# Projection stage of a hybrid decoder step: sample rows first, gates in threes, key and value columns in turn

## Chip, cores and metric

The kernel runs on one core of a Trainium2 chip. The metric is the device time of one execution in microseconds; the number to predict is the median of several runs. Engines are named PE (TensorE), DVE (VectorE), ACT (ScalarE), POOL (GpSimd) and SP (SyncE).

## What is computed

One layer of a decoder on 1040 prompt rows (16 meta tokens and 1024 prompt tokens) and 8 sample rows, each of 1024 channels. All rows are layer-normed and projected to 3584 columns; a stick-breaking attention, a gated linear recurrence (HGRN2) and an expert mixer follow. Cut to what the change touches:

```python
xp = layer_norm(concatenate([meta, x_prompt]), emb_ln_g, emb_ln_b)
xs = layer_norm(x_sample, emb_ln_g, emb_ln_b)
q_sb, k_sb, v_sb, q_hg, f_hg, i_hg, g_hg = in_proj(x, w_in)     # 7 x 512 columns
# gates of the recurrence, all rows
log_f = log(lb + (1 - lb) * sigmoid(f)); k = (1 - lb) * sigmoid(-f); q = silu(q) * HG_SCALE
# sample row s: attention over its 4096 cached positions, gathered by page_table
z = q . k * scale + bias
after = reverse_cumsum(softplus(z)) - softplus(z)
o = sum(exp(log_sigmoid(z) - after) * v)
# sample row s: one step of the recurrence
S_new = f * S + k (x) v ; o = q . S_new
```

## The kernel before, in words

Three stages run one after the other, with a barrier between them: `project_and_decode` (the one that the diff touches), `hgrn_steps` (the recurrence of the prompt) and `stream` (attention of the prompt and the experts). Data between them goes through scratch tensors in HBM.

**Rows and weights.** The 1048 rows are padded to 9 blocks of 128; block 8 holds the last 16 prompt rows, the 8 sample rows and zeros. `embed(b)` (L707) norms a block in place in one of three buffers `x`; SP stores it to `xn` and loads the next block into the buffer (`load_x`, L267) when PE has turned the block and the store has landed. PE's `turn(b)` (L572) transposes the block to PSUM, ACT's `turned(b)` (L442) copies it into `xnT`, which keeps all rows. POOL sets the buffer of block 8 to zero ahead of its load (L414 to L416), and gathers only behind that. The weights come in 14 groups of 256 columns, in the order of `COL_ORDER`, three in flight (`load_w`, L282).

**Units.** All projection work is a list `units` (L146 to L159), which PE and ACT both walk in order: `turned` (queries of the prompt, columns on the partitions, 384 rows each), `sample` (queries of the 8 sample rows), `f` and `q` (gates, 338 or 372 rows each), `rows` (128 rows by 256 columns: the values of the recurrence `I_HG`, then `K_SB`, `V_SB`, `G_HG`). PE's `project(n)` (L584) fills one of four PSUM tiles, ACT's `projected(n)` (L467) empties it, into a staging buffer that is stored when a group is complete. `needs[n]` says up to which block the rows have to be turned before a unit. A unit of key columns is turned once more for the prompt attention (`turn_keys`, L610; `turned_keys`, L522), and the turned keys are stored from a buffer in the memory of x, so ACT waits for the first group's store before it turns the second (L530).

**Gates.** A pair of heads has six items m (two heads, three windows of rows). ACT makes the sigmoids (L487, L500), DVE f (`gate`, L758), ACT its logarithm (L455), DVE the running sums (`decay_sums`, L768), ACT the exponentials (L462, L464), DVE the factors (`factors`, L792), and SP stores them (`store_factors`, L297). The factors of item m lie in one of two buffers, so DVE waits at L778 for the store of item m-2. DVE does this in nine slots a pair (`gate_slot`, L810).

**Sample attention.** POOL gathers the cached keys and values of a sample row, 4 tiles of 128 x 4096 words each, into a ring of 5 tiles (`gather`, L419), in the order k0, k1, v0, k2, v1, k3, and so on. A tile goes out when the tile five places before it is used up. DVE multiplies each key tile with the query and sums (`products`, L851: L858 and L861). The loop over sample rows s on DVE (L936 to L949) is: `logits(s)`, products (s+1, 0), `suffix_sums(s)`, which waits for ACT's `logs(s)`, products (s+1, 1), `exponents(s)`, which waits for PE's `sum_after(s)`, products (s+1, 2), `output(s-1)`, products (s+1, 3). ACT's `exps(s)` makes the weights, PE's `values(s)` (L632) multiplies them with the value tiles and frees these; it waits for `output(s-1)`.

**What sets the order.** Tables written by hand. `AFTER_AT` and `VALUES_AT` say behind which unit PE does `sum_after(s)` and `values(s)`; ACT does `logs(s)` three units and `exps(s)` two units ahead of these (L564 to L567). `SLOTS_AT` says behind which products (number 4s+g) DVE does which gate slots. `STATE_AT`, `LOAD_S_AT`, `STORE_S_AT` and `NEW_ROWS_AT` place the recurrence step of the sample rows (`state`, L837, `state_products`, L656, `state_outputs`, L669); DVE has its first two steps in the last round (L933). `LOAD_W_AT`, `LOAD_Q_AT`, `STORE_F_AT` and `STORE_O_AT` order SP's transfers. The places are counted in units; `unit_at(t)` finds one by the running sum of `weight`.

SP's program starts with the loads of blocks 0, 1 and 2, the norm's gain and shift, and two weight groups (L319 to L325); then for each block its store and the load of the block three further on (L338 to L342), then the third weight group and the walk over the units. The queries of the sample rows are loaded (`load_q(0)`, `load_q(1)`) when all units of the query columns are over (L347 to L350).

Of the kernel before, what the change touches and what calls it, by code (L numbers as in the profile page):

```python
# [97 lines left out]
def suffix_matrices(nc, pool, incl, strict):  # L98
# [17 lines left out]
             K_SB, K_SB + W_COLS, V_SB, V_SB + W_COLS, G_HG, G_HG + W_COLS)  # L116
# [17 lines left out]
def project_and_decode(nc, io, scr):  # L134
# [25 lines left out]
    needs = [3 * u[3] + 2 if u[0] == "turned" else NB - 1 for u in units]  # L160
# [17 lines left out]
    STORE_S_AT = {unit_at(t + 4): b for b, t in enumerate(state_at)}  # L178
    LOAD_S_AT = {unit_at(t): b for b, t in enumerate((90, 91.2, 92.4, 93.6, 99, 102.2, 106.5, 108.5))}
    NEW_ROWS_AT = unit_at(91)  # L180
    SLOTS_AT = {n + 8 * p: (p, slots) for p in range(2) for n, slots in ((4, (0, 1, 2)), (5, (3, 4)), (6, (5, 6)), (7, (7, 8)))}
# [3 lines left out]
    STORE_O_AT = {unit_at(begins[n] + 15): s for n, s in VALUES_AT.items() if begins[n] + 15 < begins[-1]}  # L185
# [3 lines left out]
    with ExitStack() as ctx:  # L189
# [59 lines left out]
        q_ready, factors_ready, factors_stored = sem("q_ready"), sem("factors_ready"), sem("factors_stored")  # L249
# [15 lines left out]
        def _(sp):  # L265

            def load_x(b):  # L267
                u = b % XR
                if b >= XR:
                    sp.wait_ge(xn_turned, b - XR + 1)  # L270
                    sp.wait_ge(xn_stored[u], 16 * (b // XR))
# [25 lines left out]
            def store_factors(m):  # L297
# [3 lines left out]
                sp.dma_start(scr["factors"][h, :, c0:c0 + n], x_all[:, (m % 2) * 56 * CHUNK:(m % 2) * 56 * CHUNK + n]).then_inc(factors_stored, 16)  # L301
# [36 lines left out]
            for b in range(NB):  # L338
                sp.wait_ge(xn_ready, b + 1)
                sp.dma_start(xn_scr[b * P:(b + 1) * P, :], x[b % XR][:, :]).then_inc(xn_stored[b % XR], 16)  # L340
                if b + XR < NB:
                    load_x(b + XR)  # L342
# [95 lines left out]
        def _(act):  # L438
# [115 lines left out]
            for n in range(len(units)):  # L554
# [11 lines left out]
                if n + 2 in VALUES_AT:  # L566
                    exps(VALUES_AT[n + 2])  # L567

# [1661 lines left out]
```

## Time and profile before

| | us |
|---|---|
| median of 3 runs | 4585.95 |
| lowest, highest | 4583.18, 4591.31 |
| profiled execution | 4577.73 |
| its span in the trace | 4576.0 |
| PE busy in the span | 2986.4 |
| DVE busy | 2940.7 |
| POOL busy | 2360.7 |
| ACT busy | 859.3 |

The profile is of one execution; its times are microseconds from the start of the span. A timeline row gives start, duration, engine, line, operation, output and inputs, shape and count, and in brackets how long the engine was idle before it and what ended that. PEld is the loading of weights into PE, which runs beside its products; an engine's name with a q is its sequencer, which issues transfers and semaphores. A row of busy time by stretch gives the length of the stretch, the busy time of PE, PEld, DVE, ACT and POOL with the number of instructions, then the granted PE clock as a share of full speed, the busy share of the DMA engines and GB/s. The profile's names start with `pd_` for the first stage and `hs_` for the second.

### The profile page before, as it was taken

Reading aid. Unit: us, or ns where it says so; the run is one execution under the profiler, and the core shown is the slowest. Engines: PE = TensorE matmul, PEld = TensorE weight load, DVE = VectorE, ACT = ScalarE, POOL = GpSimd, SP = SyncE. Lnnn points to the kernel's source line nnn. Section 1 sums busy time; section 2 is a strip of 40 time slices with the busy share of each in tenths; the row PEclk is TensorE's granted clock in tenths of the full one; section 3 lists DMA queues with packets and bytes.
Section 4 is the critical chain, followed back from the end, with each engine's and each line's share of the span. In section 5 each row is a group of like instructions: output and inputs, shape, how many; then the busy total and the mean of one; then the engine's idle time right before and its main releaser. Section 6 shows DMA issues by size and latency. Waiting matters only on the chain.

```text
span 4576.0 us, 44076 instructions
## 1 busy us (share of the span) xinstructions
PE 2986.4 (65%) x12880; PEld 1633.3 (36%) x12880; DVE 2940.7 (64%) x7334; ACT 859.3 (19%) x1868; POOL 2360.7 (52%) x2200
## 2 busy tenths in 40 slices
PE   6665568798578477887467877875665753344434
PEld 3343456565354144343124443441233321111111
DVE  5575664122357756877776577777677775777775
ACT  1234111111223112333111133331111110000000
POOL 0100110000035756677676667777677776677776
PEclk9887789756575787877778867776777776677666
DMA  6364785312268989888999998999899999899998
GB/s 235 123 264 186 285 328 210 91 48 66 89 232 296 363 320 345 315 321 335 361 335 368 349 355 328 351 342 375 330 382 402 407 400 350 313 408 402 379 407 347
DMA packets 432909, 1389.10 MB, mean 304 GB/s; under 512 B 67174, under 2 KB 135014, under 8 KB 420382
## 3 DMA queue, kind: packets, MB, share of 16 engines
q0 software_dynamic: 306432, 1216.48, 69.3%
q1 hardware_dynamic: 102094, 144.95, 9.3%
q10 hardware_dynamic: 24144, 24.86, 1.5%
q8 instruction: 104, 1.70, 0.1%
q14 instruction: 135, 1.11, 0.1%
HBM read 1333.57 MB, written 56.86 MB: 304 GB/s over the span
## 4 chain that ended last, share of the span: by engine, by line
PE 22%; POOL 15%; DVE 14%; DMA 9%; issue 9%; DVEq 2%; ACT 2%; SPq 1%; ACTq 1%; PEld 0%; POOLq 0%; PEldq 0%
POOL st_rows L1461 15%; DMA st_rows<-in_peer_u,st_expert 6%; PE st_ps_q L1746 4%; PE st_ps_y L1797 4%; DVE st_rows L2022 3%; PE st_ps_m L1670 3%; PE st_ps_s L1782 2%; PE st_ps_q L1717 2%; PE st_ps_m L1694 2%; PE st_ps_m L1723 1%; PE st_ps_t L1703 1%; DMA st_rows<-in_peer_v,st_expert_v 1%; DMA st_gate<-scr_proj 1%; PE st_ps_s L1761 1%; DVE st_diag L1985 1%
## 5 line engine op out<-in xcount | busy, mean ns | idle before, releaser
L1461 POOL DMA_INDIRECT st_rows<-in_peer_u,st_expert x1024 | 1154.7, 1128 | 514.1 <-issue 311.4
L1461 POOL DMA_INDIRECT st_rows<-in_peer_v,st_expert_v x1024 | 1096.5, 1071 | 620.6 <-issue 289.5
L2022 DVE CUSTOM_DVE_ANT_0 st_rows<-st_rows,st_h 128x1024 f32<-128x1024 f32 x1024 | 1226.9, 1223 | 252.5 <-DMA st_rows<-in_peer_u,st_expert 230.9
L1797 PE MATMUL st_ps_y<-st_rows,st_diag 128*32 128x512 f32 x4096 | 895.5, 746 | 211.4 <-DMA st_rows<-in_peer_v,st_expert_v 116.7
L1782 PE MATMUL st_ps_s<-st_weight,st_pick_tokens 128*128 128x16 f32 x512 | 114.2, 362 | 612.3 <-DVEq L2080 612.3
L1797 PEld LDWEIGHTS st_ps_y<-st_rows,st_diag 128*32 128x32 f32 x4096 | 194.5, 130 | 859.4 <-DMA st_rows<-in_peer_v,st_expert_v 432.4
L1782 PEld LDWEIGHTS st_ps_s<-st_weight,st_pick_tokens 128*128 128x128 f32 x512 | 107.3, 310 | 619.6 <-DVEq L2080 619.6
L600 PE MATMUL pd_ps<-pd_w,pd_xnT 128*128 128x256 f32 x1152 | 278.4, 402 | 35.6 <-ACTq L501 25.2
L600 PEld LDWEIGHTS pd_ps<-pd_w,pd_xnT 128*128 128x128 f32 x1152 | 230.4, 203 | 80.7 <-issue 47.3
L1746 PE MATMUL st_ps_q<-st_shared 128*128 128x128 f32 (+3 forms) x1024 | 250.3, 407 | 10.1 <-issue 7.0
L1966 DVE TENSOR_TENSOR st_spread<-st_ps_s,st_own_slot 128x64 f32<-128x64 f32 x128 | 28.7, 224 | 332.3 <-PE st_ps_s L1774 205.2
L858 DVE TENSOR_TENSOR pd_kv<-pd_kv,pd_q_now 128x4096 f32<-128x4096 f32 x32 | 141.5, 4422 | 129.9 <-DMA pd_q_now<-scr_proj 66.4
L1694 PE MATMUL st_ps_m<-st_shared,st_incl 128*128 128x256 f32 (+5 forms) x352 | 159.0, 546 | 89.6 <-DVE st_shared L2055 47.8
L1746 PEld LDWEIGHTS st_ps_q<-st_shared 128*128 128x128 f32 x1024 | 187.1, 206 | 75.5 <-issue 27.3
L425 POOL DMA_INDIRECT pd_kv<-in_cache_k,pd_rows x32 | 45.1, 1411 | 286.3 <-DVE pd_z L861 205.3
L425 POOL DMA_INDIRECT pd_kv<-in_cache_v,pd_rows x32 | 31.1, 971 | 307.7 <-DVE pd_z L861 302.6
L1717 PE MATMUL st_ps_q<-st_shared 64*128 64x256 f32 (+5 forms) x352 | 164.6, 567 | 22.2 <-DMA st_shared<-scr_proj 16.1
L1585 ACT ACTIVATE st_soft<-st_best,st_neg_best 128x16 f32<-128x16 f32 x64 | 19.7, 307 | 811.0 <-DVEq L1935 796.0
L1703 PEld LDWEIGHTS st_ps_t<-st_shared 128*128 128x128 f32 (+1 forms) x704 | 141.0, 260 | 58.1 <-ACT st_shared L1580 24.1
L1570 ACT ACTIVATE st_shared<-st_ps_q,st_sb_bias 128x256 f32<-128x256 f32 (+5 forms) x176 | 82.5, 471 | 383.0 <-PE st_ps_q L1717 383.0
L604 PE MATMUL pd_ps<-pd_xnT,pd_w 128*128 128x338 f32 (+1 forms) x384 | 122.3, 481 | 49.0 <-ACTq L489 48.1
L1591 ACT ACTIVATE st_act_in<-st_act_in 128x16 f32<-128x16 f32 x64 | 13.8, 216 | 743.8 <-DVEq L2035 743.5
(313 smaller groups left out, 4465.3 us busy)
## 6 DMA issues: line engine op xcount, KB each, us to landing
st_shared<-in_w_pq_heads SPq DMA_DIRECT2D x32, 1024.0 KB, 8.2
st_rows<-in_peer_u,st_expert POOLq DMA_INDIRECT x1024, 7.4
st_rows<-in_peer_v,st_expert_v POOLq DMA_INDIRECT x1024, 7.6
pd_w<-in_w_in SPq DMA_DIRECT2D x14, 1024.0 KB, 13.2
scr_proj<-pd_stage ACTq DMA_DIRECT2D x8, 1152.0 KB, 18.0
hs_step<-scr_factors SPq DMA_DIRECT2D x40, 208.0 KB
scr_score<-st_sc_out ACTq DMA_DIRECT2D x64, 130.0 KB
st_sc<-scr_score SPq DMA_DIRECT2D x64, 130.0 KB, 6.2
```

Of the source, the lines that this page charges most:

```text
L600: ins = nc.tensor.matmul(ps[n % NPS][:, 0:W], xnT[:, c, a * P:(a + 1) * P], w[i % 3][:, c, :], start=(c == 0), stop=(c == DC - 1))
L604: ins = nc.tensor.matmul(ps[n % NPS][:, 0:nt], w[i % 3][:, c, a * P:(a + 1) * P], xnT[:, c, t0:t0 + nt], start=(c == 0), stop=(c == DC - 1))
L858: nc.vector.tensor_tensor(t.rearrange("p (k n) -> p k n", k=RUN), t.rearrange("p (k n) -> p k n", k=RUN), q_now[s % 2][:, :].unsqueeze(1). ...
L1461: pool.indirect_dma_start(rows[n % R][:, :], None, src, bass.IndirectOffsetOnAxis(ap=idx, axis=0)).then_inc(row_loaded[n % R], 16)
L1670: ins = nc.tensor.matmul(ps_m[:, n * 512:(n + 1) * 512], mT[:, c, :], w_out[:, c, n * 512:(n + 1) * 512], start=(c == 0), stop=(c == DC - 1))
L1694: nc.tensor.matmul(ps_m[0:nk, s * 512 + lo:s * 512 + W], incl[0:nk, 0:nk], soft_t[T % 4][0:nk, lo:W], start=(kb == top), stop=True, skip_g ...
L1703: ins = nc.tensor.matmul(ps_t[:, SEEN_AT * s + q * SB_DIM:SEEN_AT * s + (q + 1) * SB_DIM], wt_t[T % 3][0:nk, q * P:(q + 1) * P], v_t[pc % ...
L1717: nc.tensor.matmul(ps_q[T % 2][0:nk, lo:W], kT_t[pc % 2][d0:d0 + SB_DIM, c0:c0 + nk], qT_t[pc % 2][d0:d0 + SB_DIM, lo:W], start=True, stop ...
L1746: ins = nc.tensor.matmul(ps_q[p][:, 0:N], w_pq[q % 2][:, p, c, :], hT[:, c, 0:N], start=(c == 0), stop=(c == DC - 1))
L1782: ins = nc.tensor.matmul(ps_s[:, SPREAD + j * K:SPREAD + (j + 1) * K], pick_tokens[:, j, :], weight[k % 2][:, :], start=True, stop=True)
L1797: ins = nc.tensor.matmul(ps_y[j * QUAD:(j + 1) * QUAD, c * 512:(c + 1) * 512], diag[k % 2][:, QS * j + q, :], rows[n % R][:, c * 512:(c + ...
L2022: nc.vector.tensor_tensor_reduce(out=rows[n % R][:, :], in0=rows[n % R][:, :], in1=hb, scale=1.0, scalar=0.0, op0=ALU.mult, op1=ALU.add, a ...
```

## The change

Nothing is computed in another way; the order and the places change.

- Block 8, with the sample rows, is normed, stored and turned first, in buffer 0; its zeros are POOL's first instruction. The two `sample` units stand at the head of the list, ACT stores the queries as soon as they are there, and SP loads the first two behind the store of the fourth block, followed by the third weight group. The third block's load now comes behind the first two weight groups, and the row numbers and lower bounds are computed behind the second block instead of the third.
- The first `turned` units now need block 8 and blocks 0 to 2 (before: blocks 0 to 2), as `order` is 8, 0, 1, ...
- DVE's first four products run through the same helper as the others, and the lower bounds are completed ahead of the fourth, which the slots 0 to 2 of the first pair follow. The slots are in threes behind products 3, 4 and 5 and behind 11, 12 and 13 (before: 3, 2, 2, 2 behind 4 to 7 and 12 to 15).
- `sum_after` and `values` have new places, `exps` is one unit ahead of `values` instead of two, and all eight state steps of DVE come behind the loop. The places of the state's transfers and of the output stores move with them.
- The column groups are K, V, K, V instead of K, K, V, V.
- The semaphore of the factor stores becomes one for each of the two buffers and one for `decay`.

```diff
 COL_ORDER = (Q_SB, Q_SB + W_COLS, F_HG, Q_HG, I_HG, F_HG + W_COLS, Q_HG + W_COLS, I_HG + W_COLS,
-             K_SB, K_SB + W_COLS, V_SB, V_SB + W_COLS, G_HG, G_HG + W_COLS)
+             K_SB, V_SB, K_SB + W_COLS, V_SB + W_COLS, G_HG, G_HG + W_COLS)
...
-    units = []
+    order = (NB - 1, *range(NB - 1))
+    units = [("sample", 0, 0, 0), ("sample", 1, 0, 0)]
...
-            units += [("turned", i, c, r) for r in range(3) for c in range(2)] + [("sample", i, 0, 0)]
+            units += [("turned", i, c, r) for r in range(3) for c in range(2)]
...
-    needs = [3 * u[3] + 2 if u[0] == "turned" else NB - 1 for u in units]
+    needs = [{"sample": 0, "turned": min(3 * u[3] + 3, NB - 1)}.get(u[0], NB - 1) for u in units]
...
-    AFTER_AT = {first_of[f_groups[0]] + 8: 0, first_of[f_groups[0]] + 19: 1, first_of[f_groups[1]] + 8: 2}
-    VALUES_AT = {first_of[f_groups[0]] + 16: 0, first_of[f_groups[1]] + 3: 1, first_of[f_groups[1]] + 16: 2}
-    for s, t in enumerate((63, 72, 81, 91, 100), 3):
+    f0, f1 = (first_of[i] for i in f_groups)
+    AFTER_AT = {f0 + 11: 0, f1 - 1: 1, f1 + 12: 2}
+    VALUES_AT = {f0 + 16: 0, f1 + 1: 1}
+    for s, t in enumerate((72.5, 80.8, 89, 97.2, 102), 3):
         AFTER_AT[unit_at(t)] = s
-        VALUES_AT[unit_at(t + 5)] = s
-    state_at = (94.2, 97.5, 102, 104, 106, 108, 110, 112)
+    for s, t in enumerate((68.2, 76, 84.3, 92.5, 100.7, 104.8), 2):
+        VALUES_AT[unit_at(t)] = s
+    STORE_O_AT = {unit_at(t): s for s, t in enumerate((47.5, 69, 77, 86, 94, 102, 107))}
+    state_at = [106 + 2 * b for b in range(NS)]
...
-    SLOTS_AT = {n + 8 * p: (p, slots) for p in range(2) for n, slots in ((4, (0, 1, 2)), (5, (3, 4)), (6, (5, 6)), (7, (7, 8)))}
+    SLOTS_AT = {n + 8 * p: (p, slots) for p in range(2) for n, slots in ((3, (0, 1, 2)), (4, (3, 4, 5)), (5, (6, 7, 8)))}
...
+            load_x(1)
             load_x(0)
...
-            load_x(1)
-            load_x(2)
             load_w(0)
             load_w(1)
+            load_x(2)
...
-            for b in range(NB):
-                sp.wait_ge(xn_ready, b + 1)
...
-            load_w(2)
+            for p, b in enumerate(order):
+                sp.wait_ge(xn_ready, p + 1)
...
+                if p == 3:
+                    sp.wait_ge(q_stored, 16)
+                    load_q(0)
+                    load_q(1)
+                    load_w(2)
...
+            nc.gpsimd.memset(x[0], 0.0).then_inc(pad_ready, 1)
             nc.gpsimd.memset(zero, 0.0).then_inc(zero_ready, 1)
...
-            pool.wait_ge(xn_turned, NB - XR)
-            pool.wait_ge(xn_stored[(NB - 1) % XR], 16 * (NB // XR - 1))
-            nc.gpsimd.memset(x[(NB - 1) % XR][:, :], 0.0).then_inc(pad_ready, 1)
...
-                if n + 2 in VALUES_AT:
-                    exps(VALUES_AT[n + 2])
+                if n + 1 in VALUES_AT:
+                    exps(VALUES_AT[n + 1])
...
-                if b == 2:
+                if b == 1:
                     find_rows()
                     lower_bounds()
-            for g in range(GROUPS):
-                products(0, g)
-            lower_bounds_normed()
...
-                if s == NS - 1 and g >= 2:
-                    state(g - 2)
-
+
+            for g in range(GROUPS):
+                if g == GROUPS - 1:
+                    lower_bounds_normed()
+                next_products(0, g)
...
-            for b in range(2, NS):
+            for b in range(NS):
                 state(b)
```

## Rows read from the trace of the kernel before

**Rows 1.** Busy time by stretch, first stage (us; DMA share, GB/s last).

```profile
0.00:875.00 875.00, 574.70 (x2544) 397.48 (x2544) 471.26 (x563) 172.91 (x286) 81.95 (x86) 0.85 0.58 222
```

**Rows 2.** Timeline of all engines where the first stage ends and the second begins.

```profile
848.70 1.03 PE L676 MATMUL pd_ps_t<-pd_x,pd_gates 128*8 128x128 f32 x8
...
874.64 0.20 POOL L92 MEMSET hs_ident<- 128x128 f32 x1 [143.27 <-POOLq L49]
```

**Rows 3.** Timeline of DVE, from the last norming to the first products.

```profile
71.12 1.28 DVE L717 SCALAR_TENSOR_TENSOR pd_x<-pd_x,pd_rstd,pd_gates 128x1024 f32<-128x1024 f32 x1
...
78.92 1.28 DVE L717 SCALAR_TENSOR_TENSOR pd_x<-pd_x,pd_rstd,pd_gates 128x1024 f32<-128x1024 f32 x1
146.60 4.42 DVE L858 TENSOR_TENSOR pd_kv<-pd_kv,pd_q_now 128x4096 f32<-128x4096 f32 x1 [66.40 <-DMA pd_q_now<-scr_proj]
...
155.44 4.41 DVE L858 TENSOR_TENSOR pd_kv<-pd_kv,pd_q_now 128x4096 f32<-128x4096 f32 x1
```

**Rows 4.** Timeline of PE, end of the projection of queries.

```profile
130.50 3.62 PE L597 MATMUL pd_ps<-pd_w,pd_xnT 128*8 128x256 f32 x16
134.38 27.97 PE L604 MATMUL pd_ps<-pd_xnT,pd_w 128*128 128x338 f32 x96 [0.26 <-issue]
```

**Rows 5.** Timeline of POOL, ahead of the first gather.

```profile
60.19 0.95 POOL L416 MEMSET pd_x<- 128x1024 f32 x1 [54.48 <-DMA scr_xn<-pd_x]
```

**Rows 6.** DMA queues and issues, 55 to 100 us.

```profile
q0 software_dynamic: 720, 10.49, 56.8%
...
scr_xn<-pd_x SPq DMA_DIRECT2D x4, 512.0 KB, 10.5
```

**Rows 7.** DMA issues, 5 to 40 us.

```profile
scr_xn<-pd_x SPq DMA_DIRECT2D x3, 512.0 KB, 3.9
```

**Rows 8.** Busy time by stretch between the logits rows of DVE.

```profile
146.60:291.70 145.10, 81.37 (x300) 51.83 (x299) 107.59 (x110) 48.56 (x66) 22.99 (x11) 0.78 0.41 146
291.70:469.30 177.60, 99.89 (x376) 65.09 (x376) 116.28 (x125) 53.47 (x73) 13.49 (x14) 0.79 0.62 241
469.30:738.40 269.10, 182.85 (x962) 131.92 (x963) 171.65 (x109) 36.50 (x77) 34.02 (x35) 0.84 0.79 314
738.40:850.00 111.60, 108.86 (x571) 87.40 (x570) 17.88 (x49) 13.37 (x31) 0.00 (x0) 1.00 0.26 91
```

**Rows 9.** Waits of DVE, 146.6 to 291.7 us (total, times, longest).

```profile
DVE pd_x L785 <- DMA scr_factors<-pd_x: 19.6, 4, 8.3
DVE pd_soft L876 <- ACT pd_ez L543: 10.1, 1, 10.1
```

**Rows 10.** Waits of DVE, 291.7 to 469.3 us.

```profile
DVE pd_soft L876 <- ACT pd_ez L543: 18.3, 1, 18.3
DVE pd_kv L858 <- DMA pd_kv<-in_cache_k,pd_rows: 12.4, 2, 8.2
```

**Rows 11.** Waits of DVE, 469.3 to 738.4 us.

```profile
DVE pd_kv L858 <- DMA pd_kv<-in_cache_k,pd_rows: 49.4, 5, 19.3
DVE pd_soft L876 <- ACT pd_ez L543: 19.1, 1, 19.1
```

**Rows 12.** Busy time by stretch, two rounds of one sample row each.

```profile
536.00:587.00 51.00, 43.54 (x226) 32.86 (x222) 41.61 (x24) 9.77 (x21) 7.67 (x8) 0.93 0.93 378
587.00:644.00 57.00, 24.67 (x111) 19.65 (x104) 41.69 (x24) 5.64 (x13) 7.66 (x8) 0.76 0.89 360
```

**Rows 13.** Timeline of DVE, waiting for the logarithm of the last sample row.

```profile
741.43 0.42 DVE L876 TENSOR_TENSOR pd_soft<-pd_ez,pd_z 128x256 f32<-128x256 f32 x1 [2.25 <-ACT pd_ez L543]
```

**Rows 14.** Timeline of PE, value products, state products and last projections.

```profile
721.00 7.06 PE L642 MATMUL pd_ps_o<-pd_kv,pd_wt 128*8 128x512 f32 x64 [0.26 <-issue]
...
798.07 1.15 PE L666 MATMUL pd_ps_t<-pd_gates,pd_x 8*128 8x128 f32 x8
...
800.43 7.15 PE L600 MATMUL pd_ps<-pd_w,pd_xnT 128*128 128x256 f32 x32 [0.23 <-issue]
...
817.27 31.32 PE L600 MATMUL pd_ps<-pd_w,pd_xnT 128*128 128x256 f32 x144 [0.26 <-issue]
```

More of the change, by code:

```diff
@@ L184, in project_and_decode @@
     LOAD_Q_AT = {n: s + 2 for n, s in AFTER_AT.items() if s + 2 < NS}
-    STORE_O_AT = {unit_at(begins[n] + 15): s for n, s in VALUES_AT.items() if begins[n] + 15 < begins[-1]}
     STORE_F_AT = {n + 3: item_of(n) for n, u in enumerate(units) if u[0] == "q"}
@@ L248, in project_and_decode @@
         sig_ready, f_ready, f_log, sums_of_f, exps_ready = (sem(n) for n in ("sig_ready", "f_ready", "f_log", "sums_of_f", "exps_ready"))
-        q_ready, factors_ready, factors_stored = sem("q_ready"), sem("factors_ready"), sem("factors_stored")
+        factors_ready, factors_stored, decay_stored = sem("factors_ready"), [sem(f"factors_stored{j}") for j in range(2)], sem("decay_stored")
         k_turned, k_read, own_ready, kv_ready = (sem(n) for n in ("k_turned", "k_read", "own_ready", "kv_ready"))
@@ L265, in _, with load_x @@
         def _(sp):
[L267 to L271, printed above, removed]
+            def load_x(p):
+                u, b = p % XR, order[p]
+                if p >= XR:
+                    sp.wait_ge(xn_turned, p - XR + 1)
+                    sp.wait_ge(xn_stored[u], 16 * (p // XR))
                 if b == 0:
@@ L300, in store_factors @@
                 c0, n = r * WIN_CHUNKS * 4 * CHUNK, WINDOWS[r][1] // CHUNK * 4 * CHUNK
-                sp.dma_start(scr["factors"][h, :, c0:c0 + n], x_all[:, (m % 2) * 56 * CHUNK:(m % 2) * 56 * CHUNK + n]).then_inc(factors_stored, 16)
+                sp.dma_start(scr["factors"][h, :, c0:c0 + n], x_all[:, (m % 2) * 56 * CHUNK:(m % 2) * 56 * CHUNK + n]).then_inc(factors_stored[m % 2], 16)
             def load_state(b):
@@ L382, in _ @@
             sp.wait_ge(kT_stored, 32)
-            sp.wait_ge(factors_stored, 16 * (ITEMS + 1))
+            for j in range(2):
+                sp.wait_ge(factors_stored[j], 16 * (ITEMS // 2))
+            sp.wait_ge(decay_stored, 16)
             sp.wait_ge(o_s_stored, 16)
@@ L440, in _, with turned @@
             flat = lambda t: t[:, :, :, :].rearrange("p g h k -> p (g h k)")
-            def turned(b):
+            def turned(p):
+                b = order[p]
                 for h in range(2):
-                    act.wait_ge(t_ready[h], b + 1)
+                    act.wait_ge(t_ready[h], p + 1)
                     nc.scalar.copy(xnT[:, 4 * h:4 * h + 4, b * P:(b + 1) * P],
@@ L506, in projected @@
                     nc.scalar.copy(q_rows[:, i * W:(i + 1) * W], ps[n % NPS][0:NS, 0:W]).then_inc(ps_used, 1)
+                    if i == 1:
+                        act.drain()
+                        act.dma_start(proj[SAMPLE0:SAMPLE0 + NS, Q_SB:Q_SB + SB_WIDTH], q_rows[:, :]).then_inc(q_stored, 16)
                 else:
@@ L513, in projected @@
                     c0 = COL_ORDER[i]
-                    if kind == "sample":
+                    if kind == "turned":
                         act.dma_start(scr["qT"][2 * i:2 * i + 2].rearrange("c p t -> p c t"),
                                       stage[j][:, :, :].rearrange("p b c -> p (b c)").rearrange("p (c t) -> p c t", c=2)).then_inc(stage_stored[j], 16)
-                        if i == 1:
-                            act.dma_start(proj[SAMPLE0:SAMPLE0 + NS, Q_SB:Q_SB + SB_WIDTH], q_rows[:, :]).then_inc(q_stored, 16)
                     else:
@@ L527, in turned_keys @@
                 if m == 0:
-                    act.wait_ge(factors_stored, 16 * ITEMS)
+                    for j in range(2):
+                        act.wait_ge(factors_stored[j], 16 * (ITEMS // 2))
                 if m == NB:
```

28 lines of the change are left out of this document (12 added, 16 removed).

## The prediction

> **What bounds the kernel now.** I read the busy time of the first stage, then the timeline around its end, then the waits of VectorE (DVE) between its own landmarks, then the DMA views. The change touches the first stage alone, which lasts until 874.64 us [rows 2]; the other 3701 us of the 4576.0 us span are the same instructions. In the stage no engine is full: PE is busy 575 of 875 us, DVE 471 [rows 1]. So the stage is a chain of waits, and its end is PE's: from 738.4 to 850 PE is busy 109 of 112 us [rows 8], and its last product at 848.70 starts the closing transfers [rows 2]. What counts is how early PE may start that full stretch. It starts when DVE has the logits of the last sample row, because PE's value products of the last two rows wait for them. I therefore follow DVE from landmark to landmark: first products 146.6, logits of rows 1, 3 and 7 at 291.7, 469.3 and 738.4, PE's end 849.7.
>
> **Part A, the start.** DVE ends the norming of block 8 at 80.2 and stands still for 66.40 us, until the queries of the sample rows are projected, stored and loaded [rows 3]. After the change the samples are normed and projected first, so the queries are on their way before DVE is done. Then three of the four products of row 0 follow at once; one takes 8.84 us, from the distance of two starts [rows 3], so they run from 80 to 107 in what was idle time. The fourth is put behind the lower bounds, which need an exponential that ScalarE (ACT) makes only after its last unit of queries. So the new wait is on PE: its gates begin at 134.38 now; the two sample units, 3.62 us and a 0.26 gap each behind the queries [rows 4], go to the idle front, and the gates begin about 7.5 us earlier, at 126.9. ACT's exponential and the small steps take 2 us, so the fourth product begins at 128.9.
>
> Against this stands a collision. POOL sat 54.48 us ahead of a memset [rows 5] and gathered only behind it, from 61.1. With the memset moved to the front, the five open gathers, 10.49 MB, go out at about 27 us, as soon as the row numbers are there. In such a burst a store of a normed block takes 10.5 us [rows 6], against 3.9 us without one [rows 7]. A buffer of x must be stored and loaded again while two other blocks are normed, 2 x 7.8 = 15.6 us [rows 3]; 10.5 for the store and, as an estimate, as much for the load are 21, so a reload inside the burst is 5.4 us late. PE waits for the last block before it can end the queries, so this goes through. The ends are 0 (the slack holds) and 16 (three reloads late). I take one, as 10.49 MB at 378 GB/s [rows 12] last 28 us, hardly more than one reload. Part A: 128.9 + 5.4 - 146.6 = **-12.3 us**. The memset itself, 0.95 us [rows 5], is now POOL's first work and hidden behind the load of x, which DVE waits for anyway. The queries' loads and one weight load now sit between x loads in SP's queue, behind a wait for the stored queries; these were stored about 10 us before SP comes there, so that wait is free, and the weights behind it are the first rival.
>
> **Part B, to the logits of row 1** (145.1 us, 107.6 busy [rows 8]). Three products have left, 3 x 8.84 = 26.5 us. The wait of 10.1 us for ACT's logarithm [rows 9] also goes: it arises because that logarithm stands behind six units of gates, of which ACT had passed two when DVE came to the step that asks for it; now six gate slots precede that step. The nine slots come after three products instead of four, but hold the same steps. The stores of factors that DVE waits on, 19.6 us in four waits [rows 9], stay; two of four stand beside a gather now as before. Waits for ACT's logarithm of the gates grow a little, since three slots in a row outrun PE's units of 4.66 us (27.97 for six [rows 4]), by some 5 us, and the factor waits shrink by about as much. Part B: **-36.6 us**.
>
> **Part C, to the logits of row 3** (177.6 us). The wait of 18.3 us for the logarithm goes for the same reason. The wait for gathered keys, 12.4 in two [rows 10], grows to about 19: each round's first key tile can only be gathered when the last product of the round before has freed its slot, and with the gates elsewhere little is left to cover that. Part C: -18.3 + 6.8 = **-11.5 us**. The ends are -23 (factor stores free of the gathers) and 0 (both factor stores that fall into a burst take 10 us more).
>
> **Part D, rows 3 to 7** (269.1 us, 171.7 busy [rows 8]). These are four rounds. The key waits are 49.4 us in five, one of 19.3, and 19.1 go to the logarithm [rows 11]; what is left of the idle time, 28.9 us, is small gaps, about 6, and 23 around the two state steps. These steps now come behind the loop, with about 5 us of their work; the 19.1 and the 23 go. That one is PE reaching the value products of a row too late, so their tiles free no slot; the new places put each value product behind DVE's third product, and PE is there in time: its round has nine units (31.3), 7.5 and 0.7 [rows 14], 40 of 52 us. Four waits of about 9 stay. Sum: 171.7 - 5 + 36 + 6 of small gaps = 208.7, a round of 52.2. The undisturbed rounds bear this out: one took 51 us with PE busy 43.5, the next 57 [rows 12]. Part D: **-60.4 us**. Key columns no longer follow key columns, so ACT does not wait for the store of turned keys; but that wait lay within these rounds and is no further gain.
>
> By the Trainium skill (DMA: Bandwidth & Descriptors, Specifications) a core gets about 358 GB/s from HBM; the round of 51 us moved 378 GB/s [rows 12], 19.3 MB, so the trace is past it. By that figure, as an estimate, each round would last 53.9 us and the four together 7 us more.
>
> **Part E, the end** (111.3 us). From the logits of row 7: ACT has the logarithm ahead of the exponentials of row 6, because their units lie next to each other, so PE waits for both: the logarithm is 2.25 + 0.4 us as now [rows 13], the exponentials about 2 more. Then value products 7.5, one unit 3.5 and the sums 0.7, three units 10.4, value products 7.5; a group is 7.06 us plus a 0.44 gap, nine units take 31.3 [rows 14]. Eighteen units are left, 62.1, and eight pairs of state products, 2.4 each from 798.07 to 800.43 [rows 14], 19, and the last 1. In all 116.5, **+5.2 us**. The eight states cost PE the same as before; DVE's part of them hides behind two units each. One store of outputs of the last sample row now follows the big output copies; it adds its landing, **+2.5 us**.
>
> **Sum**: -12.3 - 36.6 - 11.5 - 60.4 + 5.2 + 2.5 = -113.1 us. The profiled execution took 4577.73 us (span 4576.0), so 4465. The median of the runs shown, 4585.95, is 8 us above it; against that the forecast is **4473 us**. The four waits whose size I bounded move it by about 20 to either side.
>
> **Rivals.** First, the DMA queues eat part of it (**0.18**). The weights issued in the midst of the x loads hold back the two x loads behind them, and the first norming ends 16 rather than 5.4 us late, +10.6; and all four rounds take 57 us, as the second of [rows 12] did, +19. That is -83: 4503. For it: a DMA share of 0.93 in a round. Against: the burst is nearly over when the weights go out. By the Trainium skill (DMA: Bandwidth & Descriptors, Queues, rings and completion order) an engine takes turns between queues by packets; the gathers' packets are 14.6 KB here (10.49 MB in 720 [rows 6]), those of the weights 1 KB, so in a burst the weights would get a sixteenth and take some 40 us. By that rule the norming, not the rounds, would lose up to 25 us.
>
> Second, the long key wait comes back under another name (**0.12**): PE is late at one value product of each round, since it also waits there for DVE's output step. A round then takes 67 us, as from 469.3 to 536 [rows 8, 12]; 4 x 15 = 60 more, -53: 4533.
>
> Third, **slower** (**0.03**): the same lateness feeds itself. A late value product delays the gather of keys, this the products, these the sums that PE waits for nine units later, so a round grows rather than settles. It decides from 28 us a round (113.1 / 4). The round from 644 to 738.4 [rows 8, 12] lasted 43 us more than the one of 51; four such make +172, that is 4586 + 59 = 4645. Against: most of that round's loss was the logarithm and state steps, which leave the loop.
>
> Fourth, no effect (**0.03**): the stage ends by something that the moves don't touch, such as the stores that close it. PE's full last 110 us speak against it.
>
> **Numbers.** The forecast has 0.64 with 4450 to 4495 as its own range. A measurement of this kernel can tell about 0.2% (9 us) from no change. Taking in the first rival and the bounds, the range is 4447 to 4512; it leaves out the second rival and the rest, 0.2. Faster is 0.64 + 0.18 + 0.12 = 0.94, same 0.03, slower 0.03.
>
> **What would show it.** Right: the first product at about 86 us or earlier, three in a row, then a wait of 20 to 30 us for the exponential; gates on PE from about 133; no wait above 3 us for the logarithm before the last row; rounds of 51 to 54 us with one key wait each; logits of row 7 at about 618; PE full from there to 735; the second stage starting at about 762. Wrong: x blocks more than 15 us late, a key wait of 15 us or more in a round, ACT blocking PE, or a second stage or third stage whose length changes by more than 10 us.

## The result, and the profile after

The changed kernel takes 4473.85 us (median of 10 runs, 4459.5 to 4485.69) against 4584.57 of the kernel before on the same chip (10 runs, 4565.53 to 4597.71): ratio 0.976, 95% interval 0.9738 to 0.9781. The forecast was 4473.0. The profiled execution took 4469.15 us, its span is 4467.4.

First the busy time by stretch: the whole first stage, then the stretches that answer to [rows 8] (fourth product of row 0, logits of rows 1, 3 and 7, PE's end).

```profile
0.00:768.44 768.44, 566.08 (x2544) 386.09 (x2544) 471.57 (x563) 175.63 (x288) 79.11 (x85) 0.89 0.66 252
138.52:250.44 111.92, 84.12 (x319) 55.62 (x317) 81.06 (x100) 51.92 (x72) 7.72 (x4) 0.89 0.42 144
250.44:414.69 164.25, 127.47 (x537) 82.28 (x538) 116.31 (x124) 59.05 (x84) 15.84 (x16) 0.88 0.69 267
414.69:619.82 205.13, 151.02 (x776) 110.65 (x776) 166.29 (x92) 31.50 (x67) 30.64 (x32) 0.90 0.95 387
619.82:739.00 119.18, 110.79 (x612) 82.95 (x612) 23.11 (x64) 14.22 (x31) 3.92 (x4) 0.97 0.36 126
```

The work is the same as in [rows 1] (DVE 471.57 against 471.26 us, PE 566.08 against 574.70); the stage is 106.2 us shorter, 768.44 instead of 874.64 [rows 2]. So it is idle time that went. The second stage lasts 253.40 us (256.73 before), the third 3445.6 (3444.6).

| part | predicted | measured |
|---|---|---|
| A, to the fourth product (before: the first) | -12.3 | -8.1 |
| B, to the logits of row 1 | -36.6 | -33.2 |
| C, to the logits of row 3 | -11.5 | -13.3 |
| D, to the logits of row 7 | -60.4 | -64.0 |
| E, to PE's end | +5.2 | +7.8 |
| tail, to the second stage | +2.5 | +4.6 |
| first stage | -113.1 | -106.2 |

DVE's timeline of the start answers to [rows 3]; the number in brackets is the idle time ahead of the row.

```profile
59.58 0.69 DVE L54 BATCH_NORM_STATS2 pd_stats<-pd_x 128x6 f32<-128x512 f32 x1 [9.64 <-DMA pd_x<-in_x_prompt]
77.34 0.69 DVE L54 BATCH_NORM_STATS2 pd_stats<-pd_x 128x6 f32<-128x512 f32 x1 [2.96 <-DMA pd_x<-in_x_prompt]
92.67 4.43 DVE L864 TENSOR_TENSOR pd_kv<-pd_kv,pd_q_now 128x4096 f32<-128x4096 f32 x1 [0.19 <-issue]
101.51 4.42 DVE L864 TENSOR_TENSOR pd_kv<-pd_kv,pd_q_now 128x4096 f32<-128x4096 f32 x1
110.33 4.42 DVE L864 TENSOR_TENSOR pd_kv<-pd_kv,pd_q_now 128x4096 f32<-128x4096 f32 x1
137.73 0.16 DVE L756 TENSOR_TENSOR pd_lb_sum<-pd_lbp 128x4 f32<-128x4 f32 x1 [18.48 <-ACT pd_lbp L566]
```

Norming ends at 92.5 us instead of 80.2, late by two waits for x; then come three products in a row and the wait for the exponential, 18.48 us. POOL's and SP's timelines show why x is late. POOL's first gather goes out early. The store of a normed block issued at 34.73 lets the next load go only at 47.49, and that load ends DVE's first wait at 59.58. The store of 47.87 lets SP go on only at 62.08, so the next block, normed at 49.9, is stored only at 63.88; its buffer's load, of 72.99, ends the second wait at 77.34.

```profile
26.55 1.10 POOL L428 DMA_INDIRECT pd_kv<-in_cache_k,pd_rows  x1 [19.95 <-DVEq L738]
```

```profile
34.73 0.32 SPq L343 DMA_DIRECT2D scr_xn<-pd_x  x1
47.49 0.33 SPq L279 DMA_DIRECT2D pd_x<-in_x_prompt  x1
47.87 0.43 SPq L343 DMA_DIRECT2D scr_xn<-pd_x  x1
62.08 0.33 SPq L279 DMA_DIRECT2D pd_x<-in_x_prompt  x1
...
63.88 0.58 SPq L343 DMA_DIRECT2D scr_xn<-pd_x  x1
72.99 0.33 SPq L279 DMA_DIRECT2D pd_x<-in_x_prompt  x1
```

DVE's waits in the changed kernel, in the order of parts B, C and D (total, times, longest), answer to [rows 9 to 11]:

```profile
DVE pd_x L791 <- DMA scr_factors<-pd_x: 19.6, 4, 8.2
DVE pd_stage L781 <- ACT pd_gates L459: 6.0, 3, 4.7
...
DVE pd_x L791 <- DMA scr_factors<-pd_x: 21.9, 4, 9.5
DVE pd_kv L864 <- DMA pd_kv<-in_cache_k,pd_rows: 11.0, 1, 11.0
...
DVE pd_kv L864 <- DMA pd_kv<-in_cache_k,pd_rows: 32.9, 4, 8.7
```

The three waits for the logarithm of a row (10.1, 18.3 and 19.1 us) are gone, and the five key waits of 49.4 us are four of 32.9. In part D no other wait is left. Its rounds last 51.4, 50.8, 51.1 and 51.8 us.

Timelines of PE and of SP at the end of the stage:

```profile
624.87 8.44 PE L648 MATMUL pd_ps_o<-pd_kv,pd_wt 128*8 128x512 f32 x64 [21.68 <-ACT pd_wt L557]
```

```profile
749.16 0.46 SPq L298 DMA_DIRECT2D scr_o_heads<-pd_o  x1
749.67 0.28 SPq L376 DMA_DIRECT2D scr_o_hg<-pd_gates  x1
760.75 5.04 SPq L381 DMA_DIRECT2D scr_o_sb<-scr_o_heads  x8
768.44 0.34 SPq L996 DMA_DIRECT2D hs_decay<-scr_decay  x1
```

PE waits 21.68 us for the exponentials of row 6. The outputs of row 7 are stored behind the big copies, and the copies that need them go 11 us later.

### The profile page after: what moved, and what is told of

Same layout as the page of the kernel before. It is cut to its first block, busy times and chain, and to the rows that moved or that the text cites. A ratio compares the mean times of both kernels' runs of the same rounds, so it can differ in the third digit from the quotient of the medians.

```text
span 4467.4 us, 44080 instructions
## 1 busy us (share of the span) xinstructions
PE 2984.5 (67%) x12880; PEld 1623.2 (36%) x12880; DVE 2941.6 (66%) x7334; ACT 862.0 (19%) x1870; POOL 2361.9 (53%) x2200
## 4 chain that ended last, share of the span: by engine, by line
PE 22%; POOL 17%; DVE 13%; DMA 10%; issue 10%; DVEq 2%; ACT 2%; SPq 1%; ACTq 1%; PEld 0%; POOLq 0%; PEldq 0%
POOL st_rows L1465 17%; DMA st_rows<-in_peer_u,st_expert 6%; PE st_ps_q L1750 4%; PE st_ps_y L1801 3%; PE st_ps_m L1674 3%; DVE st_rows L2026 3%; PE st_ps_s L1786 2%; PE st_ps_q L1721 2%; PE st_ps_m L1698 2%; PE st_ps_m L1727 2%; PE st_ps_t L1707 1%; DMA st_gate<-scr_proj 1%; DMA st_rows<-in_peer_v,st_expert_v 1%; PE st_ps_s L1765 1%; DVE st_diag L1989 1%
## 5 line engine op out<-in xcount | busy, mean ns | idle before, releaser
L606 PE MATMUL pd_ps<-pd_w,pd_xnT 128*128 128x256 f32 x1152 | 269.2, 393 | 26.8 <-ACT pd_stage L515 15.0
L1707 PEld LDWEIGHTS st_ps_t<-st_shared 128*128 128x128 f32 (+1 forms) x704 | 142.1, 261 | 57.2 <-ACT st_shared L1584 21.6
L1674 PE MATMUL st_ps_m<-st_w_out,st_mT 128*128 128x512 f32 x288 | 147.2, 676 | 6.4 <-ACTq L1510 6.4
L1707 PE MATMUL st_ps_t<-st_shared 128*128 128x64 f32 (+1 forms) x704 | 144.4, 343 | 4.5 <-ACTq L1566 3.0
```

What stands on the lines that cost most here:

```text
L606: ins = nc.tensor.matmul(ps[n % NPS][:, 0:W], xnT[:, c, a * P:(a + 1) * P], w[i % 3][:, c, :], start=(c == 0), stop=(c == DC - 1))
L1674: ins = nc.tensor.matmul(ps_m[:, n * 512:(n + 1) * 512], mT[:, c, :], w_out[:, c, n * 512:(n + 1) * 512], start=(c == 0), stop=(c == DC - 1))
L1707: ins = nc.tensor.matmul(ps_t[:, SEEN_AT * s + q * SB_DIM:SEEN_AT * s + (q + 1) * SB_DIM], wt_t[T % 3][0:nk, q * P:(q + 1) * P], v_t[pc % ...
```

## The experiments

Eleven kernels ran. The start of the second stage says most, since the unchanged stages behind it vary (last section). Before it started at 874.64, changed at 768.44.

| run | median us | ratio to before, 95% | second stage starts | against its base |
|---|---|---|---|---|
| e1, K, K, V, V | 4486.86 | 0.9792 (0.9769 to 0.9815) | 780.27 | +11.8 |
| e2, gathers late | 4455.49 | 0.9715 (0.9691 to 0.9738) | 761.86 | -6.6 |
| e3, exponentials first | 4467.39 | 0.9759 (0.9736 to 0.9782) | 761.25 | -7.2 |
| e4, store early | 4471.79 | 0.9758 (0.9738 to 0.9778) | 765.79 | -2.7 |
| e5, old gates | 4497.6 | 0.9793 (0.9768 to 0.9818) | 791.15 | +22.7 |
| e6, before with new start | 4551.97 | 0.9912 (0.9881 to 0.9943) | 840.70 | -33.9 |
| e7, e2 + e3 + e4 | 4445.11 | 0.9699 (0.9678 to 0.9719) | 747.70 | -20.7 |
| e8, e7 + weights a block later | 4466.65 | 0.9752 (0.9726 to 0.9777) | 769.32 | +21.6 |
| e9, two states in the round | 4486.22 | 0.9789 (0.9763 to 0.9816) | 780.63 | +12.2 |
| e10, old places | 4495.34 | 0.9835 (0.9789 to 0.988) | 799.41 | +31.0 |
| e11, e7 + weights last | 4443.9 | 0.9726 (0.969 to 0.9763) | 748.31 | +0.6 |

The base is the changed kernel, for e6 the one before, for e8 and e11 it is e7.

Each start of the second stage is from one execution. How far one execution can be trusted shows in the kernels that run the same code up to a landmark: the fourth product begins between 138.1 and 141.0 us in the changed kernel, e1, e3, e4, e5, e9 and e10, and at 134.3 in e2 but 129.7 in e7. So differences of 3 to 5 us at the stage's end are not told from chance by this column alone; there the stretch that the edit touches has to be read. The medians are weaker still: of the intervals only those of e6, e7 and e10 are clear of the changed kernel's, 0.9738 to 0.9781, and e2's touches it.

**The order of the column groups**, with the waits for the stores of turned keys that belong to it.

```diff
-             K_SB, V_SB, K_SB + W_COLS, V_SB + W_COLS, G_HG, G_HG + W_COLS)
+             K_SB, K_SB + W_COLS, V_SB, V_SB + W_COLS, G_HG, G_HG + W_COLS)
```

> The changed kernel with the column groups in the old order K, K, V, V. My theory: ScalarE waits some 35 us for the store of the first turned keys, but PE has about 8 us of slack in each round and the round is set by DVE and the key gathers, so the time is 0 to 8 us above that of the changed kernel (4474 to 4482 us). Rival: the wait for the store (40.2 us for ScalarE, 27.3 us for PE in the kernel before) is paid in full again, 27 us or more above the changed kernel (4500 or more).

It costs 11.8 us, more than expected. The waits of this run from 514 to 580 us, and DVE's timeline, show the chain:

```profile
ACT pd_x L537 <- DMA scr_kT<-pd_x: 36.0, 1, 36.0
...
PE pd_ps_t L626 <- ACTq L517: 29.3, 1, 29.3
POOL pd_kv L428 <- PE pd_ps_o L648: 20.9, 4, 18.5
...
DVE pd_kv L864 <- DMA pd_kv<-in_cache_k,pd_rows: 7.9, 1, 7.9
```

```profile
546.35 0.42 DVE L882 TENSOR_TENSOR pd_soft<-pd_ez,pd_z 128x256 f32<-128x256 f32 x1 [14.25 <-ACT pd_ez L549]
```

ACT waits 36.0 us for the store of the first turned keys and PE 29.3 for ACT, so the units ahead of the row's logarithm are late, ACT makes it late, and DVE waits 14.25 us for it. That is what the round is longer by, 65.3 us instead of 51.1. POOL's wait for the value products costs nothing here, since DVE's key wait is 7.9 us as elsewhere. The kernel before has the same chain: ACT waited 40.23 us, until 640.76, and in the round that follows DVE waited 19.1 us for the logarithm [rows 11].

```profile
640.76 0.37 ACT L531 COPY pd_x<-pd_ps_t 128x256 f32<-128x256 f32 x1 [40.23 <-DMA scr_kT<-pd_x]
```

My text had put the store's wait within the rounds and called it no gain.

**The gathers behind the norming.**

```diff
+            pool.wait_ge(xn_turned, 6)
```

> The changed kernel, but POOL waits until six blocks are turned before it gathers the first keys (about 58 us instead of 26.6). Theory: the burst of five gathers is what made two loads of x late (12.6 us of waits on DVE), so these waits vanish, the gates on PE begin at about 127 instead of 136.7 us, and everything after shifts: 8 to 10 us faster than the changed kernel (about 4465). Rival: the x loads are late because of the weights ahead of them in the same queue, or the first keys now arrive too late for the first products: no gain (4474).

DVE ends the norming at 85.4 us instead of 92.5, and its waits for x fall from 12.6 us to one of 4.3. So the burst of gathers made most of the delay. The gates begin 4.2 us earlier and the second stage 6.6, less than the 8 to 10 I expected. The median is 18 us lower; what is more than 6.6 is not explained by this stage (last section).

**The exponentials of row 6 ahead of the logarithm of row 7.** The sums of row 7 go two units later, and the logarithm with them.

```diff
-    for s, t in enumerate((72.5, 80.8, 89, 97.2, 102), 3):
+    for s, t in enumerate((72.5, 80.8, 89, 97.2, 104), 3):
```

> The changed kernel with the sums of the last sample row placed two units later (unit 90), so that ScalarE makes the exponentials of row 6 ahead of the logarithm of row 7. Theory: the 21.7 us that PE waits for these exponentials shrink to about 8 (the last value tile), and the gain is bounded by the value tiles of row 7: 4 to 12 us faster than the changed kernel (about 4467). Rival: that wait is hidden behind the logits of row 7 or the gathers anyway: 0 to 2 us.

PE's timeline: the value products of row 6, which began at 624.87, begin at 610.56, before the logits of row 7 (619.60). From these logits to PE's end it is 112.4 us instead of 119.1, so most of the 7.2 us lies where the edit acts.

```profile
610.56 7.66 PE L648 MATMUL pd_ps_o<-pd_kv,pd_wt 128*8 128x512 f32 x48 [4.26 <-issue]
620.16 1.91 PE L648 MATMUL pd_ps_o<-pd_kv,pd_wt 128*8 128x512 f32 x16 [1.94 <-DMA pd_kv<-in_cache_v,pd_rows]
```

**The last outputs stored ahead of the copies.**

```diff
-    STORE_O_AT = {unit_at(t): s for s, t in enumerate((47.5, 69, 77, 86, 94, 102, 107))}
+    STORE_O_AT = {unit_at(t): s for s, t in enumerate((47.5, 69, 77, 86, 94, 102, 107, 122.5))}
```

> The changed kernel with the store of the last row's heads issued from the table, ahead of the large output copies instead of behind them. Theory: of the 29.5 us between PE's last product and the second stage, the 4.6 us more than before vanish, about 4 us faster (4470), and the stretch is 25 us again. Rival: the end is set by the landing of the large copies, so nothing changes (29 us).

From PE's end to the second stage it is 24.4 us instead of 29.5. SP's timeline shows the last copies directly behind the others:

```profile
732.84 0.29 SPq L298 DMA_DIRECT2D scr_o_heads<-pd_o  x1
...
751.08 0.46 SPq L376 DMA_DIRECT2D scr_o_hg<-pd_gates  x1
751.65 5.03 SPq L381 DMA_DIRECT2D scr_o_sb<-scr_o_heads  x8
765.79 0.33 SPq L996 DMA_DIRECT2D hs_decay<-scr_decay  x1
```

PE itself ended 2.5 us later in this one execution, as its start was late by about that much; the tail's gain is 5.1. The stage's end alone, 2.7 us earlier, would not show it.

**The gates as before**, with the places of rows 0 to 2 that belong to them.

```diff
-    SLOTS_AT = {n + 8 * p: (p, slots) for p in range(2) for n, slots in ((3, (0, 1, 2)), (4, (3, 4, 5)), (5, (6, 7, 8)))}
+    SLOTS_AT = {n + 8 * p: (p, slots) for p in range(2) for n, slots in ((4, (0, 1, 2)), (5, (3, 4)), (6, (5, 6)), (7, (7, 8)))}
```

> The changed kernel with the gate slots in groups of 3, 2, 2, 2 behind products 4 to 7 and 12 to 15 as in the kernel before, and with the old places of the sums and value products of sample rows 0 to 2. Theory (parts B and C): DVE waits for the logarithms of rows 0 and 2 come back, 10 and 18 us, so the time is 20 to 30 us above the changed kernel (about 4500). Rival: the grouping itself costs nothing and the start alone carries the gain of these parts: 0 to 5 us above.

From the fourth product to the logits of row 1 it is 118.8 us (111.9 changed), on to row 3 179.5 (164.3); behind that the rounds are alike. DVE's timeline has the wait for the logarithm of row 0 back, 10.13 us; that of row 2 is 19.9 us:

```profile
176.89 0.42 DVE L882 TENSOR_TENSOR pd_soft<-pd_ez,pd_z 128x256 f32<-128x256 f32 x1 [10.13 <-ACT pd_ez L549]
```

**The start alone.** The kernel before with the new order of blocks, sample units first, the early memset and SP's new order; of the rest of the change it has only the split semaphores.

```diff
-    units = []
+    order = (NB - 1, *range(NB - 1))
+    units = [("sample", 0, 0, 0), ("sample", 1, 0, 0)]
...
-            for g in range(GROUPS):
-                products(0, g)
-            lower_bounds_normed()
+            for g in range(GROUPS):
+                if g == GROUPS - 1:
+                    lower_bounds_normed()
+                next_products(0, g)
```

> The kernel before with the start of the changed one alone: block 8 and the sample queries first, early gathers, first products before the lower bounds; gates, places, state steps and column order as before. Theory: part A (8 us as measured) and the three products (26.5 us) are kept to the end, 30 to 38 us faster than before (about 4550). Rival: later steps are tied to PE's units, so DVE runs into waits there and less than 15 us is left (4570 or more).

It is ahead by 33.4 us at the logits of row 1, by 34.2 at row 3, 33.5 at row 7 and 33.9 at the second stage. So here the gain at the start passed whole through the old order.

**Three repairs together**: the edits of e2, e3 and e4.

> The changed kernel with the edits of three experiments together: gathers held back until six blocks are turned, the sums of row 7 two units later, the last outputs' store ahead of the final copies. My theory: each takes time from a different part of the chain (start, end, tail), so they add: 6.6 + 7.2 + 5.1 = 18.9 us, and the second stage starts at 749.5 (749 to 752) instead of 768.4. Rival: start and end are not independent, since an earlier start shifts DVE against PE's units and the sums of row 7 again come in PE's way; then a part is lost and it starts at 755 or later.

They add within the scatter: the second stage starts at 747.70, 20.7 us earlier than the changed kernel and 1.8 better than the sum. By stretches it is 9.5 us at the logits of row 7, 6.5 from there to PE's end and 4.8 in the tail; the first is more than e2's 6.8, since the start of this execution was 4.6 us earlier than e2's with the same code. Of 4445.11 against 4473.85 us, 29 us, the stage explains 21; what is more lies within the spread of the later stages. This version beats both kernels.

**The weights one block later in SP's queue, then last**, both on top of e7.

```diff
-                if p == 3:
+                if p == 4:
```

> As the kernel before it in this call, and the first queries' loads and the third weight group one block later in SP's queue (behind the store of the fifth block and the load of the eighth). My theory: the one x wait of 4.3 us that is left is these weights' doing, so it shrinks to under 1 us, the norming ends at 81 to 82 us instead of 85.4, and the gates begin 2 to 4 us earlier. Rival one: that wait is the store-and-load time of the buffer itself, so nothing changes (within 1 us). Rival two: the norming ends earlier but PE, at half clock on the queries, is the later one, so the gates move by under 1 us.

It went the other way. SP's waits of this run, 40 to 96 us, and DVE's timeline:

```profile
SPq L274 <- DMA scr_xn<-pd_x: 30.1, 3, 25.5
...
SPq L279 <- PEq L589: 6.4, 1, 6.4
```

```profile
96.49 0.69 DVE L54 BATCH_NORM_STATS2 pd_stats<-pd_x 128x6 f32<-128x512 f32 x1 [23.36 <-DMA pd_x<-in_x_prompt]
```

The weights were issued at 61.15, the gathers began at 62.12, and the store of x behind the weights, issued at 61.63, took until 87.77. The norming ended at 104.2 us, 20.5 later than in e7. That is the first rival of the prediction, with twice its price for the norming, one place away from where the change put the weights. Not all of the 25.5 us need be the weights' doing: in the changed kernel a store amid the gathers took up to 14.2 us with no weights issued just ahead of it.

```diff
-                if p == 3:
+                if p == 5:
```

> The kernel with the three repairs, and the first queries' loads and the third weight group behind the load of the last block of x. My theory: a store or load of x is only late where one megabyte of weights was issued ahead of it in the same queue while the gathers run, so now no wait for x of over 1 us is left, the norming ends at 81 to 82 us (83.7 with the repairs, 104.2 with the weights one block ahead), and the second stage starts 0 to 2 us earlier than 747.7. Rival: the gathers alone hold back whatever store comes after 62 us, so the norming ends at 95 us or later here too.

With the weights behind the last load of x the store issued at 59.64 is over in 5 us and the norming ends at 83.9; time and stage end are those of e7 within their spread. This store went out 1.9 us ahead of the first gather (61.56), so it does not show that a store amid the gathers is quick. And my theory on the rest fell: a wait for x of 3.5 us is left. Its load went out at 65.11, amid the gathers, and took 11 us; e7 has the same, from 65.27 to 76.00, though its weights had gone out at 47.45. In the changed kernel the load of 72.99, behind the gathers, took 4.4 us. So with no weights near it a load amid the gathers takes some 6 us longer. DVE's timelines, of this run and of e7:

```profile
76.24 0.69 DVE L54 BATCH_NORM_STATS2 pd_stats<-pd_x 128x6 f32<-128x512 f32 x1 [3.48 <-DMA pd_x<-in_x_prompt]
```

```profile
76.00 0.70 DVE L54 BATCH_NORM_STATS2 pd_stats<-pd_x 128x6 f32<-128x512 f32 x1 [2.39 <-DMA pd_x<-in_x_prompt]
```

A smaller part comes from SP, which issued the store ahead of this load 1.7 us after the block was normed, because it stood at an earlier load. Its waits and PE's rows name the cause:

```profile
SPq L279 <- PEq L589: 6.2, 1, 6.2
```

```profile
45.31 13.01 PE L601 MATMUL pd_ps<-pd_xnT,pd_w 128*128 128x384 f32 x32 [0.71 <-ACTq L453]
58.15 1.04 PE L587 MATMUL pd_ps_t<-pd_ident,pd_x 128*128 128x128 f32 x8
```

Two units of queries stand ahead of the turn of the next block on PE, and SP may load only when that block is turned. Moving these units was not tried, and what it would give is open.

**Two state steps in the last round again**, as early as the turned keys leave their PSUM tile.

```diff
+                if s == NS - 1 and g >= 2:
+                    state(g - 2)
...
-            for b in range(NS):
+            for b in range(2, NS):
```

> The changed kernel with DVE's first two state steps again in the round of row 7 (and the new rows, state loads and the first two state products placed for them as early as the last turned keys allow). My theory from the idle time of the kernel before (23 us around the two steps, and their work of about 5): the round from logits 6 to logits 7 lasts 65 to 80 us instead of 51.8, some 5 come back at the end, and the second stage starts 8 to 23 us later. Rival: the idle time of before came from PE being late for another reason (the old places of the value products), so the steps cost only their work: the round lasts 55 to 58, and the stage ends within 3 us of the changed kernel's.

The round from row 6 to row 7 lasts 67.4 us instead of 51.8, and from there to PE's end it is 3.8 shorter. DVE's timeline shows two waits that the steps bring with them, 10.0 us in all; their work is the rest:

```profile
613.64 0.87 DVE L841 TENSOR_SCALAR pd_x<-pd_gates,pd_ident 8x512 f32<-8x512 f32 x2 [4.55 <-DMA scr_kT<-pd_x]
619.98 1.12 DVE L851 SCALAR_TENSOR_TENSOR pd_x<-pd_x,pd_f_s,pd_ps_t 128x128 f32<-128x128 f32 x4 [5.47 <-DMA pd_x<-in_state_hgrn]
```

**The old places of sums and value products** of rows 3 to 7 (and the value products of row 2).

```diff
-    for s, t in enumerate((72.5, 80.8, 89, 97.2, 102), 3):
+    for s, t in enumerate((63, 72, 81, 91, 100), 3):
...
-    for s, t in enumerate((68.2, 76, 84.3, 92.5, 100.7, 104.8), 2):
+    for s, t in enumerate((65.2, 68.2, 77, 86, 96, 105), 2):
```

> The changed kernel with the sums and value products of rows 3 to 7 (and the value products of row 2) behind the units where they stood before; gates, start, column order and state steps stay changed. My theory from the prediction: the old places make PE late or early against DVE's round, so that some value products free their tiles late and one key wait of 15 us or more comes back; the second stage starts 10 to 30 us later than 768.4. Rival: the rounds are bound by gathers and DVE alone (51 us each with one key wait of 8 us), the places hardly matter once the gates and state steps are out of the way, and the second stage starts within 5 us of 768.4.

It costs 31.0 us, 23.4 of them in the round from row 3 to row 4 (74.8 us instead of 51.4). PE's timeline and POOL's waits (380 to 560 us):

```profile
436.54 0.63 PE L633 MATMUL pd_ps_after<-pd_scan,pd_later_only 128*128 128x32 f32 x2 [65.42 <-DVEq L891]
...
446.15 7.06 PE L648 MATMUL pd_ps_o<-pd_kv,pd_wt 128*8 128x512 f32 x64
```

```profile
POOL pd_kv L428 <- PE pd_ps_o L648: 36.6, 4, 34.3
```

PE came to the sums of row 3 65.4 us too early and stood there; the value products of row 2 stand two units behind them, so POOL waited 34.3 us for their tiles, and the keys of row 4 came late. DVE's loss is two key waits, 23.3 us where the changed kernel has one of under 9, and 8.5 us for the exponentials of row 2; none reaches the 15 us that I expected of one.

## Why the prediction was right, and where it was off

The total is off by 6.9 us of 113 in the first stage (106.2 measured); the second stage gave 3.3 and the third took 0.9. For the profiled execution I had 4465, it took 4469.15. The median hits closer than that (4473.85 for 4473.0), which is luck of some microseconds. Of the signs, two missed: the first product came at 92.67 us for my 86, and the wait for the exponential was 18.48 for 20 to 30. Both follow from the late norming.

**A.** The mechanism held: products in the old idle time, a new wait for the exponential, gates on PE first. The size of the collision was wrong: I had one reload 5.4 us late, there were two, 12.6 us in all, and the gates began at 136.73 for my 132.3. My 10.5 us was a median of four stores [rows 6]; the median hardly moved (10.9), but the two stores that counted took 12.8 and 14.2 us up to the next load. The first of these and its load, 12.1 us, make 24.9 for my 21. The second reload was late by a path that I had left out: SP works in order, so a store that is over late holds back the stores of other buffers too. The upper bound, 16, held. e2 prices the burst at about 6.6 us of the stage.

**B and C.** DVE's busy time fell by 26.5 us, as three products say, and the logarithm waits went. B's idle time fell by 6.7 us, not 10.1: the waits for the gates' logarithm grew from 2.6 to 6.0, a little less than foreseen, but the factor waits did not shrink for them (19.6, the same as [rows 9]). In C the key wait was overrated, 11.0 instead of 19 (and -18.3 with 12.4 grown to 19 is -11.7, not -11.5); against that the waits for factor stores and for the gates' logarithm, which I had left as they were, grew by 5.1 us. So C's size comes from errors that partly cancel. e5 prices the gates, with the places of rows 0 to 2, at 22.7 us.

**D.** Rounds of 51.3 us on average for my 52.2; key waits 32.9 for 36. The sum was right, the reasons less so. For the long key wait I had PE reach value products too late. The step before that is that PE is early at the sums, which hold it and what stands behind. e10 shows it with 65.4 us, and the kernel before had it too, at the sums of row 3 in the very round of the 19.3 us wait:

```profile
485.18 0.64 PE L627 MATMUL pd_ps_after<-pd_scan,pd_later_only 128*128 128x32 f32 x2 [44.67 <-DVEq L885]
```

The 19.1 us for the logarithm I let go without naming a cause, and I gave the order of the columns nothing; e1 shows that this order is the cause, 14.25 us of wait and 11.8 at the stage's end. I had the two state steps at 23 us of idle and 5 of work; 4.0 of the 23 were a wait for the store of an earlier row's output, 70 us before the first step. e9 has 15.6 in the round and 3.8 back, 12.2 in all, in the new setting. Whether the three prices are independent is not shown.

By the Trainium skill (DMA: Bandwidth & Descriptors, Specifications) a core gets about 358 GB/s from HBM; the same row makes it half of what a stack of HBM gives two cores. Only one core runs here, and the rounds moved 387 GB/s, so for this kernel the figure is no bound, and the trace decides.

**E.** I saw that the logarithm of row 7 stands ahead of the exponentials of row 6, and priced only the 4.7 us from the logits on (5.05 measured, 619.82 to 624.87). What I did not price is that PE stands still for 21.68 us before, with units to do; e3 takes 7.2 us of that away. The stand has a second price: the value products behind it took 8.44 us for my 7.06, at a granted clock of 0.83 on average, between the levels of 1.2 and 2.4 GHz, where the 14.6 us behind them have 1.00, the upper one. That is 1.4 of the 2.6 us by which E came out longer.

**Tail.** The mechanism was right and its size too small, 2.5 for 4.6; e4 gives 5.1, since the copies behind the store wait too.

**Rivals.** The first came true by half: the norming ended 12.3 us late of its 16, but mostly by the gathers and not the weights, and with rounds of 51 us the queues took nothing there. Its rule on packets (the Trainium skill, DMA: Bandwidth & Descriptors, Queues, rings and completion order) is borne out in direction by e8: one megabyte of weights of small packets took 20.5 us beside the gathers (9.4 in e7, ahead of them), half of the 40 it would give, and the store behind it 25.5. The second and third rivals did not occur; e10 shows that the second is real in the one round whose sums stand too early. In e10 the long round did not feed itself: 74.8 us, then 55.7, 51.4 and 51.2, which speaks against the third.

The start put in alone and the other parts undone one by one give 33.9 (start) + 22.7 (gates) + 31.0 (places) + 12.2 (states) + 11.8 (columns) = 111.6 us, against 106.2 for all. The difference of 5.4 us can be what they share, but it is no more than the scatter of five single executions.

## What to carry to other kernels

Follow one engine from landmark to landmark and price the idle time between them, not the busy time: the work stayed the same here, and 106 us went. Where an order is written by hand, look at each place where an engine may come too early as well as too late, since what stands behind the wait is late then. Before a burst of gathers is moved forward, list the small stores and loads that run through it in a chain; here one place in the queue made 20 us. And before a wait is named as the cause of a longer round, look whether the engine that sets the round waits for it: in e1 POOL's 18.5 us cost nothing and DVE's 14.25 were the whole loss.

## What was not expected of the hardware

The second stage has the same instructions in every kernel, and it lasted 256.7 (before), 253.4 (changed), 253.5 (e9), 239.8 (e2) and 239.9 us (e10) in single executions; the other kernels lie between. The busy time by stretch, second stage, of the kernel before and of e10:

```profile
874.64:1131.37 256.73, 239.04 (x1440) 168.05 (x1440) 55.04 (x200) 45.97 (x80) 1.37 (x6) 0.62 0.21 52
```

```profile
799.41:1039.28 239.87, 222.85 (x1440) 157.48 (x1440) 55.06 (x200) 46.04 (x80) 1.36 (x6) 0.67 0.23 56
```

The granted clock of PE is 0.62 in one and 0.67 in the other, and PE's own busy time differs by 16 us. The third stage ranged from 3438.5 to 3468.7 us. What sets the clock there is open; it does not follow the change (0.62 before, 0.63 changed, 0.68 in e2, which differs from the changed kernel by one wait in the first stage). It limits what a median of a few runs can tell, and is why the experiments are read at the end of the first stage.
